# Attention scores: one VectorE instruction per head for bias and row minimum

**Trace summary.** The page is one execution under the profiler, slowest core; times in us unless marked ns, Lnnn a source line. Parts: engine busy times, 40 slices in busy tenths (PEclk is TensorE's granted clock), DMA queues, the critical chain, the costliest instruction groups (busy, mean ns, idle before and its releaser), DMA issues.

```text
span 2695.4 us, 48579 instructions; the slowest of 8 cores (2692.0 to 2695.4 us)
## 1 busy us (share of the span) xinstructions
PE 2276.1 (84%) x14394; PEld 1251.1 (46%) x14394; DVE 1663.1 (62%) x2942; ACT 1452.6 (54%) x3175; POOL 1273.9 (47%) x1225
## 2 busy tenths in 40 slices
PE   3545597999969997999979997999969997999697
PEld 1223443545445553545445553545445553545343
DVE  1274457765678467765778467765678467764271
ACT  1252346764567456764567446664567446653371
POOL 2234425672267334672267334672267434672372
PEclk8767798999989998999979998899989999899899
DMA  9999999735413362235413362225513362224242
GB/s 132 163 149 159 154 192 176 145 108 170 157 56 124 116 207 95 95 112 177 150 64 124 118 198 95 95 94 171 175 48 132 106 207 106 79 97 147 94 140 87
DMA packets 133096, 351.29 MB, mean 130 GB/s; under 512 B 17731, under 2 KB 84460, under 8 KB 114412
## 3 DMA queue, kind: packets, MB, share of 16 engines
q1 hardware_dynamic: 56908, 304.13, 34.3%
q0 software_dynamic: 75936, 44.06, 15.5%
HBM read 375.43 MB, written 48.26 MB: 157 GB/s over the span
## 4 chain that ended last, share of the span: by engine, by line
PE 67%; DVE 13%; issue 7%; ACT 4%; POOL 4%; DMA 2%; another core or an unknown queue 2%; DVEq 1%; POOLq 0%; ACTq 0%; SPq 0%
PE ps L919 33%; PE ps L1172 10%; PE ps L1148 3%; DVE rN L1609 2%; DVE nm L1613 2%; PE ps L959 2%; PE ps L1121 2%; PE ps L1135 2%; DMA rH<-ada_w 2%; PE ps L909 1%; PE ps L1067 1%; PE ps L901 1%; PE ps L1071 1%; PE ps L1057 1%
## 5 line engine op out<-in xcount | busy, mean ns | idle before, releaser
L919 PE MATMUL ps<-uT,wr 128*128 128x512 bf16 x4928 | 1136.8, 382 | 39.6 <-DVE rF L1754 12.5
L919 PEld LDWEIGHTS ps<-uT,wr 128*128 128x128 bf16 x4928 | 473.0, 98 | 569.3 <-issue 62.6
L1172 PE MATMUL ps<-rH,wr 128*128 128x512 bf16 x1408 | 322.0, 381 | 21.8 <-POOL rH L1959 21.8
L1967 POOL TENSOR_TENSOR rF<-rF 128x511 f32<-128x511 f32 x176 | 223.4, 1270 | 159.5 <-DVE rF L1757 143.0
L1576 DVE SCALAR_TENSOR_TENSOR rN<-ps,vec,rN 128x509 f32<-128x509 f32 (+2 forms) x288 | 212.6, 747 | 61.2 <-ACT hdn L1295 41.1
L1959 POOL TENSOR_TENSOR rH<-rF 128x512 bf16<-128x512 f32 x176 | 223.3, 1271 | 56.4 <-ACT rF L1428 41.0
L1172 PEld LDWEIGHTS ps<-rH,wr 128*128 128x128 bf16 x1408 | 135.2, 98 | 174.7 <-issue 28.6
L1870 POOL TENSOR_TENSOR rN<-dqk 128x512 bf16<-128x512 bf16 x64 | 65.7, 1038 | 272.4 <-ACT dqk L1299 211.8
L1953 POOL TENSOR_TENSOR xh<-xh,rH 128x1024 f32<-128x1024 f32 x64 | 150.5, 2353 | 61.2 <-DVE rH L1741 50.4
L1946 POOL TENSOR_TENSOR por<-por,half 128x1 f32<-128x1 f32 x64 | 35.2, 553 | 297.5 <-DVE por L1732 297.4
L1749 DVE SCALAR_TENSOR_TENSOR rF<-ps,vec,rF 128x511 f32<-128x511 f32 x176 | 131.0, 744 | 67.3 <-ACT hff L1415 67.0
(11 more groups left out here) (226 smaller groups left out, 4136.2 us busy)
## 6 DMA issues: line engine op xcount, KB each, us to landing
wr<-wsc_up SPq DMA_DIRECT2D x88, 1024.0 KB, 4.9
wr<-wsc_dn SPq DMA_DIRECT2D x64, 704.0 KB, 4.3
wr<-wsc_ma SPq DMA_DIRECT2D x32, 768.0 KB, 4.4
wr<-wsc_md SPq DMA_DIRECT2D x32, 768.0 KB, 4.8
xnb<-x SPq DMA_DIRECT2D x32, 512.0 KB, 7.0
xh<-x SPq DMA_DIRECT2D x32, 512.0 KB, 7.3
wr<-wsc_wo SPq DMA_DIRECT2D x16, 1024.0 KB, 4.9
out<-xh SPq DMA_DIRECT2D x32, 512.0 KB, 4.7
```

Source lines behind the costliest of these rows:

```text
L919: i = mm(out=p, lhsT=wu[:, kc, c0:c0 + 128], rhs=uT[t % 2][:, kc, :], start=kc == 0, stop=kc == KC - 1)
L1172: i = mm(out=p, lhsT=wd[:, f, (oc % 2) * 128:(oc % 2) * 128 + 128], rhs=hidT[:, fc, :], start=fc == 0, stop=fc == NPAIR - 1)
L1967: tt(out=acc, in0=acc, in1=fft[pr % 2][:, 1:T], op=ALU.add).then_inc(*G_up.up("v"))
```

**Old kernel.**

| | before |
|---|---|
| time, median of 3 runs | 2701.66 us (2699.81 to 2746.36) |
| profiled execution, span of the slowest core | 2695.4 us (8 cores: 2692.0 to 2695.4) |
| TensorE matmul busy | 2276.1 us (84%) |
| VectorE busy | 1663.1 us (62%), 2942 instructions |
| ScalarE busy | 1452.6 us (54%), 3175 instructions |
| GpSimd busy | 1273.9 us (47%), 1225 instructions |

**Task.**

```python
scores = jnp.einsum('bnqhgd,bnkhd->bnhgqk', qb, kb) * (hd ** -0.5)   # 128 queries, 256 keys
scores = jnp.where(mask, scores + bias, NEG_INF)                      # bias: one table per head, shared by all blocks
m = jnp.maximum(jnp.max(scores, axis=-1, keepdims=True), sink)        # one sink per head
p = jnp.exp(scores - m)
probs = p / (jnp.sum(p, axis=-1, keepdims=True) + jnp.exp(sink - m))
out = jnp.einsum('bnhgqk,bnkhd->bnqhgd', probs, vb)
```

**Change tried.** The three instructions for two heads become two, one per head. Each reads its head's scores and bias, writes their sum to SBUF and, in an accumulator that starts from the head's negated sink, keeps the running minimum. Since it is a minimum, everything has its sign turned: q is scaled by -0.125, the bias table is stored negated, and the exponential takes scale -1. The score bank is marked free after the second head's instruction ("m"), as no separate mark for the bias add is left.

```diff
-        P_sc, V_sc, A_ex = sig("p_sc", "s"), sig("v_sc", "b", "r", "m"), sig("a_ex", "p")
+        P_sc, V_sc, A_ex = sig("p_sc", "s"), sig("v_sc", "e", "m"), sig("a_ex", "p")
...
-                    p = take(bank, V_sc.at("b", n))
+                    p = take(bank, V_sc.at("m", n))
...
-                fn(out=qT[:, c, :], in_=ps[BANK["q", t, c]], func=AF.Copy, scale=0.125).then_inc(*A_q.up("q"))
+                fn(out=qT[:, c, :], in_=ps[BANK["q", t, c]], func=AF.Copy, scale=-0.125).then_inc(*A_q.up("q"))
...
-                        i = fn(out=P[:, h, 0:nk], in_=sc[i_ % 2][:, e, 0:nk], func=AF.Exp, bias=nm[g % 2][:, h:h + 1], accum_out=den[g % 2][:, h:h + 1])
+                        i = fn(out=P[:, h, 0:nk], in_=sc[i_ % 2][:, e, 0:nk], func=AF.Exp, bias=nm[g % 2][:, h:h + 1], scale=-1.0, accum_out=den[g % 2][:, h:h + 1])
...
-                    cp(out=bias[:, 2 * i:2 * i + 2, :], in_=v3(ps[i], 2, 256)).then_inc(*V_set.up(f"b{i}"))
+                    ts(out=bias[:, 2 * i:2 * i + 2, :], in0=v3(ps[i], 2, 256), scalar1=-1.0, scalar2=None, op0=ALU.mult).then_inc(*V_set.up(f"b{i}"))
...
-                    tt(out=sc[i_ % 2][:, :, 0:nk], in0=v3(ps[BANK["at", t, b, i_]], 2, 256)[:, :, 0:nk], in1=bias[:, 2 * i_:2 * i_ + 2, 256 - nk:256],
-                       op=ALU.add).then_inc(*V_sc.up("b"))
-                    w.wait_ge(*V_sc.at("b", n))
-                    h = slice(2 * i_, 2 * i_ + 2)
-                    dve.tensor_reduce(out=nm[g % 2][:, h], in_=sc[i_ % 2][:, :, 0:nk], axis=AX.X, op=ALU.max, negate=True).then_inc(*V_sc.up("r"))
-                    w.wait_ge(*V_sc.at("r", n))
-                    tt(out=nm[g % 2][:, h], in0=nm[g % 2][:, h], in1=nsink[:, h], op=ALU.min).then_inc(*V_sc.up("m"))
+                    for e in range(2):
+                        h = 2 * i_ + e
+                        dve.tensor_tensor_reduce(out=sc[i_ % 2][:, e, 0:nk], in0=ps[BANK["at", t, b, i_]][:, 256 * e:256 * e + nk], in1=bias[:, h, 256 - nk:256],
+                                                 scale=1.0, scalar=nsink[:, h:h + 1], op0=ALU.add, op1=ALU.min, accum_out=nm[g % 2][:, h:h + 1]).then_inc(*V_sc.up("em"[e]))
```

More of the change, by code:

```diff
@@ L2042, in _ @@
                 w.wait_ge(d_o[b], 16 * NTILES)
+    mybir.codegen_inst_isa_subclasses(nc)
     return nc
```

**Predicted.** VectorE was taken to bound the attention stretch: of about 85 us freed, 60 us lie on the path, less 15 to 20 us for ScalarE, plus a few for the clock, about 50 us less: 2652 us, range 2595 to 2705.

**Outcome.** The edit saved 1.2% of the run time.

The kernel after takes 2671.79 us (median of 5 runs, lowest 2668.16) beside 2706.77 us for the kernel before in the same comparison. The ratio is 0.988, with a 95% interval of 0.9858 to 0.9902: 1.2% or about 32 us faster, within the 2% band. Both medians include disturbed executions; the ratio leaves them out.

A forecast was written before the change was run, and what follows sets the result against it.

The forecast's parts named there:

- VectorE bounds the attention stretch: Attention stretch of each tile: VectorE sets the pace, busy 20.93 of 25 us, a pair of heads starting every 1.77 us.
- The price of the fused operation: Score steps on VectorE: about 0.5 us per fused instruction, 1.0 us a pair instead of 1.68, freeing about 85 us.
- About 70% of the saving, 60 us, lies on the path: Chain of waits: it holds 121 of about 177 us of the first two instructions, so 60 us of the saving counts.
- ScalarE then catches up: Attention stretch after the change: two exponentials take about 1.1 us a pair, close to VectorE's new pace; 15 to 20 us off.
- A few us for a higher granted clock: TensorE in the attention stretch: a shorter pause raises its granted clock and gives a few us back.
- The way to a slower kernel: Fused operation at half rate or with large fixed cost: 0.95 us each, 1.9 us a pair, about 2722 us; chance 0.08.

**Why the prediction was right in direction and range, and too large in size.**

The main cause of the gain: one fused instruction per head shortens VectorE's pace from 1.76 to 0.81 us a pair of heads, in the attention stage of a tile (from its first score matmul to the first transpose of the post-norm), which VectorE bounded, and the stage goes from 72.5 to 68.1 us in each later tile; over the whole kernel the ratio is 0.988 (0.9858 to 0.9902), about 32 us, of which these stages carry 26. Losing the small third instruction of each pair, the minimum with the sink, is enough for most of it: with that instruction alone dropped from the kernel before, the ratio was 0.9904 (0.9868 to 0.9939) and the stage 69.0 us. No run merged the bias add and the maximum and kept the minimum. As the gain stops where other engines take over, whichever part is removed first, this split holds for this order of removal.

- **VectorE bounds the attention stretch: right for the kernel before.** The chain ran through bias add and maximum there; in the last attention block of a tile VectorE waited for no other engine, and 3.5 us a tile came from dropping a 0.16 us instruction.
- **The price of the fused operation, estimated as about 0.5 us a head and 85 us of VectorE freed: right.** It measured 481 ns, with an accumulator read of 83 ns that overlaps the next instruction, and freed 79 us by the sums of the instructions. Two of them start 0.41 us apart at best, so a pair takes 0.81 us where 1.0 us was forecast. The plain bias add of 256 columns measured 425 ns, and the fused form 56 ns more. The Trainium skill, page "VectorE: DVE Perf Modes", section "The TRN2 errata — SBUF-src ops pay a fixed extra latency per instruction", has (N + 151) cycles at 0.96 GHz for a float32 add of two tensors; an estimate by it is 424 ns at 256 columns, and the trace agrees for the bias add, which reads one of its inputs from PSUM.
- **"About 70% of the saving, 60 us, lies on the path": right as long as VectorE was last, wrong for the whole saving.** The small minimum is 38 of the 210 us of busy time, and dropping it alone gained about 26 us (0.9904 of 2700; 16 to 36 us by the interval), about two thirds. It costs 0.36 us of a pair's 1.76 us where VectorE sets the pace: 0.16 us of work, and a start of what depends on the reduction at 0.79 us instead of 0.61 us. Merging add and maximum freed another 41 us of busy time, 0.59 us a pair, and brought 0.9 us a tile more. With the fused instruction cut to half its columns, VectorE had another 0.27 us a pair less, and the stage moved from 68.1 to 67.9 us.
- **"ScalarE then catches up", 15 to 20 us taken off and a few given back: this is the term that was mis-sized, and an engine was missing in it.** 70% of the 79 us freed is 55 us; 32 arrived, so about 23 us have to come off, where the forecast took off 10 in the net. The engine that now releases the end of the stage is GpSimd, with a chain of powers (3.38, 2.90 and 0.56 us) that VectorE's post-norm instruction needs. Before, that chain ended 1.8 us or more ahead of VectorE; after, VectorE stands 0.4 to 0.9 us for it in each of the six tiles. The last block, from the first of these powers to the post-norm instruction, took 9.1 us before, 7.9 without the small minimum and 7.4 after, and stayed at 7.4 when VectorE's or ScalarE's part was made lighter. With the two long powers replaced by short products, on top of the half-width fused instruction, it took 6.6 us, the stage went from 67.9 to 66.9 us, and the ratio was 0.9836 (0.9811 to 0.9861).
- **That ScalarE catches up is right as a mechanism, but not as a price.** VectorE waits 1.3 us for the exponentials in the last block after the change and did not wait there before. Exponentials a fifth shorter and without row sums left the stage at 68.0 us, as VectorE's wait for GpSimd grew from about 0.5 to 1.1 us. What they are worth once GpSimd is out of the way stays open.
- **Left out of the prediction: the first tile.** Its output stage starts about 7 us earlier, but on the mean of the cores the second tile's attention starts at 400 us as before, while the weight casts fill the DMA engines. On the slowest core GpSimd stood 24 us at the issue of a cast. This is read from the traces; no run tested it.
- **A few us for a higher granted clock: not shown, and small if there.** The mean over the 8 cores rises from 0.913 to 0.918. A shorter time at a low clock raises that mean by itself; the stretches between the six stages, where a faster TensorE would show, are 3.5 us shorter in all.
- **The way to a slower kernel, a fused operation of 0.95 us: did not come about,** at 481 ns.

A rival explanation was the stretches of the small instruction. In the kernel before it runs up to 1.3 us when a GpSimd instruction of 512 or 1024 columns is under way, and it ends when that one ends (core 5):

```profile
1056.05 1.04 POOL L1870 TENSOR_TENSOR rN<-dqk 128x512 bf16<-128x512 bf16 x1 [2.45 <-PE ps L951]
1056.13 0.97 DVE L1615 TENSOR_TENSOR nm<-nm,nsink 128x2 f32<-128x2 f32 x1
```

The run that settles it wrote the same minimum as a reduction of two columns: 157 ns every time, 18 us less of busy time, a stage of 72.0 us beside 72.5, and a ratio of 0.9994 (0.9978 to 1.001). So the stretches cost at most 0.5 us a tile; why so little was not taken apart.

**What to carry to other kernels.**

Price a short dependent instruction by the distance between the starts of its neighbours, not by its busy time: here 0.16 us of work cost 0.36 us on each pair of heads, and dropping it alone gave most of what the full fusion gave. Credit a saving on the bounding engine only up to the next engine's arrival, and look for that engine in the whole fixed order, GpSimd's small powers included. Over the 16 pairs of a tile, the first 0.36 us a pair (5.8 us) brought 3.5 us, the next 0.59 us a pair (9.4 us) only 0.9 us. When two engines arrive close together, making one of them lighter shows nothing in the time; read whether the wait for the other grew, as it did here from 0.5 to 1.1 us. A group's mean that is far above its median (298 against 161 ns) is a reason to look, but not yet a cost.

**What the runs showed of the hardware.**

- A VectorE instruction of 2 columns in the forms TENSOR_TENSOR (both inputs in SBUF) and TENSOR_SCALAR (one input, against a constant) is stretched from 0.16 or 0.17 us up to 1.30 us beside a GpSimd tensor instruction of 512 or 1024 columns, and ends with it (27 of 128 times a core in the kernel before). As TENSOR_REDUCE it never is (156 to 159 ns, 128 times a core, though such a GpSimd instruction was under way 190 times on the 8 cores). Beside GpSimd's powers over 1 to 16 columns the two-input form was not stretched either, 160 times on the 8 cores of the kernel before, as here (core 5):

```profile
1069.96 2.90 POOL L1878 TENSOR_TENSOR pcol<-ssc,half 128x16 f32<-128x16 f32 x1
...
1071.65 0.16 DVE L1615 TENSOR_TENSOR nm<-nm,nsink 128x2 f32<-128x2 f32 x1
```

  The Trainium skill, page "SBUF — State Buffer", section "SBUF: two separate sides", says that VectorE instructions in a 2-port mode or with two SBUF inputs share a port pair with GpSimd, and that whichever engine starts first holds it for its whole instruction. By that rule, the traces agree for the two-input form beside the wide GpSimd instructions and for the reduction. The one-input form would have to be in a 2-port mode, which no trace shows directly, and the powers do not fit the rule, as the 0.16 us above show.
- After the start of a VectorE reduction of 0.69 us, an instruction that waits for it started at 0.79 us, one that does not at 0.61 us.
- The fused VectorE operation with its accumulator takes 481 ns over 256 columns and 348 ns over 128, and the accumulator read comes as a second instruction of 83 ns. A second one starts 0.41 us after the first.
- On GpSimd, a power over 128x16 float32 takes 3.0 to 3.4 us (exponent 0.5) or 2.90 us (exponent -1), a product of the same size 0.2 to 0.7 us.
- Between two GpSimd instructions that issue casting DMAs, the engine stood 24.06 us with nothing in the trace to release it, at a time when the DMA engines were full (a share of 1.07 between 337 and 362 us), and the instructions behind waited with it.
